# Unread matmuls at stage borders and in the recurrence of a two-block transformer kernel, with re-ordered steps around them

## The chip, the cores and the metric

The kernel runs on all 8 cores of one Trainium2 chip. Each core has five engines with instruction streams of their own, which wait for one another through semaphores: TensorE (PE, with its weight loads as PEld), VectorE (DVE), ScalarE (ACT), GpSimd (POOL) and SyncE (SP), which issues the transfers. The metric is the device time of one execution on the slowest core, in microseconds; a comparison uses the median of several executions.

## The reference

Two transformer blocks of width 1024 are applied to 1024 tokens, batch 1, in float32. The first block mixes tokens in two ways side by side, RWKV-7 on 512 channels and gated linear attention (GLA) on the other 512, and is where the change lies. Cut to that:

```python
def rwkv7_scan(r, decay, k, v, kk, b, reverse):           # 8 heads of 64, over time
    def step(S, inp):
        r_t, w_t, k_t, v_t, kk_t, b_t = inp
        sa = jnp.einsum('bhij,bhj->bhi', S, -kk_t)
        S = (S * w_t[:, :, None, :] + sa[..., None] * b_t[:, :, None, :]
             + v_t[..., None] * k_t[:, :, None, :])
        return S, jnp.einsum('bhij,bhj->bhi', S, r_t)

decay = jnp.exp(-jnp.exp(-softplus(-(w0 + tanh(w_lo) @ w_up)) - 0.5))   # one per direction
a = sigmoid(a0 + a_lo @ a_up)
kk = k * k_k / norm(k * k_k);  k = k * (1 + (a - 1) * k_a);  b = kk * a
y = rwkv7_scan(..., False) + rwkv7_scan(..., True)         # forward and backward in time
y = (group_norm(y) * ln_w + ln_b + sum(r * k * r_k) * v) * (sigmoid(g_lo) @ g_up)

z = xn @ w_in                                              # both mixers' inputs
qkv = silu(centred_dwconv(qkv, conv_w))                    # GLA: taps before, own, after
log_a = log_sigmoid(a_lo @ a_up + a_b) / 16
o = gla_chunked(q, k, v, log_a) + flipped(gla_chunked(...))
h = h + rms_norm(concat(y_rwkv, y_gla) @ w_out) ...        # then two feed-forwards, a gate,
                                                           # and the second, modulated block
```

`mod = silu(c) @ ada_w + ada_b`, a vector of 6144 values, scales and shifts the second block; the kernel calls it the modulation. Nothing in the reference corresponds to the products that the change adds: no one reads what they give.

## The kernel before

Every core owns 128 of the 1024 tokens and computes its own states: it runs the other tokens' blocks as a stream of six blocks of 128 (`SB = 6`) towards its own window of two blocks (`W`, 256 tokens). Channels lie on partitions, tokens along the free dimension. The stages follow one another, each a block of five programs, one for each engine, that ends in a barrier of all engines. On core 7 of the profiled execution they lie so:

- `gla_project` (0 to 145.4 us): 13 weight tiles of 128 output channels (`NT_G`, nine of them over a core's whole stream). A tile is split into a high and a low part (`split_high` on ScalarE L213, `split_low` on VectorE) and multiplied as high x high, high x low, low x high (`products`, L245). VectorE drains each accumulator (`drain`, L506), and the convolution's outer taps are weighed by ScalarE (`weigh`, L382 and L389), but for the last full tile, whose second taps GpSimd weighs (L467). ScalarE then applies SiLU (`shape`) and the gate (`gate`, L404). `to_end` is the suffix sum of the decays, which ScalarE exponentiates in step 10. `modulation.add` puts pieces of the modulation's multiplication on VectorE beside the tiles: `BESIDE_ATTENTION` says how many in each step.
- `gla_stream`, `gla_mix` (145.7 to 194.3): the states and the two blocks of the window; `own_scores`, `value_tokens` (L863), `scores` and `from_block` are TensorE's steps.
- `rwkv_project` (194.6 to 342.8): 14 weight tiles in the same way. The modulation's sums over partitions are groups of 32 one-column matmuls (`modulation.product`, L1109): two groups ahead of tile 0, two behind tile 13, the rest beside tiles.
- `rwkv_prepare` (343.3 to 381.6): for each of four pairs of heads TensorE makes the decay, the rate and the spread norms (L1372 to L1387), ScalarE the sigmoids (L1396 to L1408), VectorE the running sums by a masked scan (`tensor_tensor_scan`, L1438), then `kk` (L1449) and `b` (L1454), GpSimd `k` (L1466). The scan's mask `keep`, 9 x 128 columns, is loaded from the constants at the stage's start. The six bias columns of each pair are made by VectorE before the first sigmoid.
- `rwkv_mix` (382.3 to 591.1): the recurrence, ten turns of two directions and a last half turn. A turn inverts a 64 x 64 triangular matrix of each head in five levels: `level_mx` (TensorE), a mask (VectorE), `level_xx` (TensorE), a copy (ScalarE), a transpose (VectorE). Between them stand the state's steps of the turn before (`state_part`) and the front of the next turn. The order on each engine is written out by hand in `step`. Ahead of the first turn, the front of turn 0 stands alone: value transposes (L1871), beta scores, kappa scores (L1854), two groups of token transposes.
- `finish` (592.8 to 614.8): group norm, bonus and gate of the RWKV output; TensorE has four groups of four products with 256 columns (L2261), and then nothing. VectorE ends the stage.
- The back end (615.5 to 960): all the later projections (L2542), whose weights come through a ring of transfers.

The order of TensorE's steps in one turn, as it stands in the code of before:

```python
for n in levels:                       # 1 .. 5
    level_mx(t, n)                     # n == 1: also front_nv(t), front_v(f)
    if s is not None and n >= 4:
        state_part(s, n)
    level_xx(t, n)                     # waits for VectorE's mask of level n
    if s is not None and n < 4:
        state_part(s, n)
    ...                                # one front group of the next turn
```

Of the kernel before, what the change touches and what calls it, by code (L numbers as in the profile page):

```python
# [19 lines left out]
P = 128  # L20
# [7 lines left out]
CH = 64  # L28
# [139 lines left out]
def eps(core, which):  # L168
    a = CONST["eps"] * P + which
    return core.const[:, a:a + 1]  # L170

# [89 lines left out]
def gla_project(core, w, h, xn_hi, xn_lo, by_token, c, lora, zs, zw, gates, logs, keep, up, dram, modulation):  # L261
# [5 lines left out]
    with ExitStack() as ctx:  # L267
# [101 lines left out]
        def _(act):  # L369
# [5 lines left out]
            def weigh(n):  # L375
# [8 lines left out]
                if n == LAST_FULL:  # L384
                    return
# [43 lines left out]
            for s in range(2, NT_G + 3):  # L429
                if s <= LAST_FULL + 1:  # L430
                    w.split_high(act, s + 1)
                if s > LAST_FULL:
                    w.split_high(act, s + 2)
# [19 lines left out]
                if s == 10:  # L453
                    act.wait_ge(suffix, 1)
                    act.activation(to_end, to_end, ACT.Exp, scale=1 / 16).then_inc(suffix_exp, 1)

        @block.gpsimd
        def _(pool):
# [3 lines left out]
            pool.wait_ge(loaded, LOADS)  # L462
            pool.wait_ge(drained, LAST_FULL + 1)
            pool.wait_ge(blended, convs_before(LAST_FULL))
            x, t = with_halo(LAST_FULL), ORDER_G[LAST_FULL]
            for b in blocks(LAST_FULL):
                ins = pool.tensor_scalar(after[:, b], x[:, b, 2:HB], taps[:, t - 1, 1, b:b + 1], None, ALU.mult)  # L467
            ins.then_inc(after_made, 1)

        @block.vector  # L470
        def _(dve):
# [80 lines left out]
            for s in range(1, NT_G + 2):  # L552
                if 2 <= s != LAST_FULL + 2:
                    w.split_low(dve, s + 1)
                if s - 1 < NT_G:
                    drain(s - 1)
# [25 lines left out]
                if s == 9:  # L582
# [118 lines left out]
def gla_mix(core, dram_const, z, logs, state, y, spare, next_weights):  # L701
# [8 lines left out]
    with ExitStack() as ctx:  # L710
# [139 lines left out]
        def _(pe):  # L850
# [120 lines left out]
            from_block(NBLK - 1)  # L971

# [74 lines left out]
class Modulation:  # L1047
# [5 lines left out]
    BESIDE_ATTENTION, BESIDE_RWKV = [2, 1, 1, 1, 2, 3, 0, 2, 2, 1, 1, 0, 0], [2, 3, 3, 3, 3, 2, 3, 2, 3, 2, 3, 3, 0, 0]  # L1053
# [71 lines left out]
def rwkv_project(core, w, xn_hi, xn_lo, by_token, decay_in, zk, zv, zr, gate_in, dram, modulation, y_gla, gates, norms, lora_w, lora_a):  # L1125
# [5 lines left out]
    with ExitStack() as ctx:  # L1131
        def sb(name, shape):
# [14 lines left out]
            core.sem(f"rp_{x}") for x in ("mask_loaded", "loaded", "ready", "drained", "around", "half_mixed", "mixed", "tanh_made", "masked"))  # L1147
        block = ctx.enter_context(nc.Block())
# [97 lines left out]
        def _(dve):  # L1246
# [3 lines left out]
            dve.wait_ge(ready, 2)  # L1250
            for s in range(NT_R + 2):
# [20 lines left out]
                if 2 <= s < 6:  # L1272
# [5 lines left out]
                                             ).then_inc(gla_scaled, 1)  # L1278
                if s == 11:
# [7 lines left out]
            dve.wait_ge(masked, 1)  # L1287

        @block.tensor
        def _(pe):  # L1290
# [19 lines left out]
            modulation.product(pe, 0)  # L1310
            gla_norms(0)
            modulation.product(pe, 1)
            for s in range(NT_R):
# [5 lines left out]
                if s:  # L1319
# [3 lines left out]
            for g in modulation.LAST:  # L1323
                modulation.product(pe, g)


def rwkv_prepare(core, decay_in, lora, zk, cum, kk, b, dram, norms, lora_w, lora_a):
# [3 lines left out]
    with ExitStack() as ctx:  # L1331
        def sb(name, shape):
            return ctx.enter_context(nc.sbuf_tensor(f"rq_{name}", shape, F32))
        bias = sb("bias", [P, HEAD_PAIRS, SB])
        keep = sb("keep", [P, 9 * P])
        ka_rest, kk_minus = sb("ka_rest", [P, HEAD_PAIRS]), sb("kk_minus", [P, HEAD_PAIRS])
# [3 lines left out]
        DECAY_BANKS, RATE_BANKS, NORM_BANKS = 0, 4, 6  # L1340
        names = ("loaded", "ready", "decayed", "sigmoid", "rated", "rate_made", "widened", "spread", "half_biased", "biased", "kk_made", "b_made", "factor_made", "k_made", "cum_made")
# [1784 lines left out]
```

## Time and profile before

| | us |
|---|---|
| Three executions | 964.79, 959.87, 961.59 |
| Median | 961.59 |
| The profiled execution: its own time | 962.63 |
| The profiled execution: span of the slowest core (7) | 960.8 |
| Spans of cores 0 to 7 | 956.9, 952.4, 948.5, 956.7, 956.9, 951.0, 950.2, 960.8 |
| Busy on core 7: TensorE | 853.4 (89%) |
| Its weight loads | 801.3 (83%) |
| VectorE | 561.0 (58%) |
| ScalarE | 345.7 (36%) |
| GpSimd | 183.2 (19%) |

The mean clock that was granted to TensorE is 0.918 of full speed on core 7 and 0.923 to 0.936 on the others. Times in the rows count from the start of the span on the core named (core 7 where none is). A row of a timeline gives the start in us, the busy time in us, the engine, the line, the operation, output and inputs with their shapes, the number of instructions that were grouped, and in brackets the idle time ahead of it with what ended it ("<-DVE rows L506": VectorE's write of `rows` on line 506; "PEq" is TensorE's own sequencer). An f32 product of this kernel stands as two matmul instructions. A row of the windows gives the stretch, its length, the busy time of TensorE, its weight loads, VectorE, ScalarE and GpSimd (each with the number of instructions), the mean granted clock, the DMA share and GB/s.

### The profile page before, as it was taken

The page shows a single profiled execution, that of the slowest core. Times are in us where ns is not written, and L with a number is a line of the kernel's source. Part 1 is how long each engine was busy: PE and PEld are TensorE (multiplying, and loading weights), DVE is VectorE, ACT ScalarE, POOL GpSimd, SP SyncE. Part 2 cuts the span into 40 slices and gives each one's busy share as a digit, 9 for nine tenths or more (in the row PEclk, how much of TensorE's full clock was granted, in tenths as well). Part 3 has the DMA queues.
Part 4 walks back from the last instruction along what each step waited for, and adds up shares of the span by engine and source line. Part 5 has one row for each costly group of instructions (what it writes and reads, how often), then busy time and mean ns, then how long its engine had stood idle before and what let it go on. Part 6 is the DMA issues. An engine that isn't in the chain of part 4 may idle for free. (4 is left out here: it accounts for less than half of the span.)

```text
span 960.8 us, 25569 instructions; the slowest of 8 cores (948.5 to 960.8 us)
## 1 busy us (share of the span) xinstructions
PE 853.4 (89%) x11084; PEld 801.3 (83%) x11084; DVE 561.0 (58%) x1081; ACT 345.7 (36%) x786; POOL 183.2 (19%) x210
## 2 busy tenths in 40 slices
PE   5898976699999993798999997499999879999997
PEld 4798965599999962798888996499999879899996
DVE  4866975827987778356677674522220246733376
ACT  6368655522223164233333322140001231331165
POOL 0000030002224234655556610010000010000000
PEclk9999978879989976578999998799999989999999
DMA  9645412074767100000000002998887959978992
GB/s 267 176 133 154 109 45 75 3 214 124 201 189 208 42 25 15 25 4 4 4 4 5 4 4 69 320 335 298 287 267 262 308 180 249 337 261 295 251 266 69
DMA packets 112691, 146.26 MB, mean 152 GB/s; under 512 B 4738, under 2 KB 87426, under 8 KB 112580
## 3 DMA queue, kind: packets, MB, share of 16 engines
q1 hardware_dynamic: 112580, 144.63, 49.2%
q8 instruction: 88, 1.44, 0.6%
q14 instruction: 23, 0.19, 0.1%
HBM read 144.08 MB, written 0.52 MB: 151 GB/s over the span
## 5 line engine op out<-in xcount | busy, mean ns | idle before, releaser
L2542 PE MATMUL be_ps<-be_x,be_raw 128*128 128x130 f32 (+2 forms) x1792 | 205.3, 277 | 4.1 <-ACT be_x L2664 3.9
L2542 PEld LDWEIGHTS be_ps<-be_x,be_raw 128*128 128x128 f32 x1792 | 204.3, 192 | 4.8 <-issue 3.3
L245 PE MATMUL gp_acc<-xn_hi,wg_high 128*128 128x390 f32 (+1 forms) x216 | 55.0, 340 | 22.3 <-DVE wg_low L232 9.2
L1237 POOL TENSOR_TENSOR mixer<-rp_edge 128x256 f32<-128x256 f32 (+1 forms) x22 | 32.2, 1479 | 166.2 <-DVE rp_edge L258 166.2
L245 PEld LDWEIGHTS gp_acc<-xn_hi,wg_high 128*128 128x128 f32 x216 | 39.9, 206 | 26.5 <-DVE wg_low L232 9.2
L2704 ACT ACTIVATE be_gate<-be_gate_in 128x130 f32<-128x130 f32 (+1 forms) x44 | 15.7, 358 | 123.4 <-DVE be_gate_in L2861 123.3
L245 PE MATMUL rp_acc<-xn_hi,wr_high 128*128 128x390 f32 (+1 forms) x256 | 59.9, 325 | 0.0
L245 PE MATMUL rp_acc<-xn_hi,wr_low 128*128 128x390 f32 (+1 forms) x256 | 58.7, 321 | 0.0
L245 PE MATMUL rp_acc<-xn_lo,wr_high 128*128 128x390 f32 (+1 forms) x256 | 58.6, 320 | 0.0
L245 PE MATMUL gp_acc<-xn_lo,wg_high 128*128 128x390 f32 (+1 forms) x216 | 53.1, 332 | 0.0
L245 PE MATMUL gp_acc<-xn_hi,wg_low 128*128 128x390 f32 (+1 forms) x216 | 53.0, 331 | 0.0
L2791 DVE RECIPROCAL be_root<-be_root 128x130 f32<-128x130 f32 (+1 forms) x6 | 5.8, 965 | 76.1 <-ACT be_root L2639 76.1
L1854 PE MATMUL rw_ps<-rw_mx,rw_xt 64*64 64x32 f32 x1280 | 48.9, 228 | 0.9 <-issue 0.4
L1854 PEld LDWEIGHTS rw_ps<-rw_mx,rw_xt 64*64 64x64 f32 x1280 | 44.9, 144 | 4.0 <-issue 2.7
L2865 DVE TENSOR_TENSOR be_up_in<-be_ps,be_root 128x130 f32<-128x130 f32 (+1 forms) x44 | 12.9, 293 | 57.6 <-PE be_ps L2542 57.6
L245 PEld LDWEIGHTS rp_acc<-xn_hi,wr_high 128*128 128x128 f32 x256 | 44.4, 195 | 0.1
L245 PEld LDWEIGHTS rp_acc<-xn_lo,wr_high 128*128 128x128 f32 x256 | 44.0, 194 | 0.0
L245 PEld LDWEIGHTS rp_acc<-xn_hi,wr_low 128*128 128x128 f32 x256 | 43.8, 194 | 0.0
L1103 DVE SCALAR_TENSOR_TENSOR ada_parts<-ada,c,ada_parts 128x1024 f32<-128x1024 f32 x28 | 41.7, 1488 | 2.7 <-DMA ada<-in_ada 0.8
L245 PEld LDWEIGHTS gp_acc<-xn_hi,wg_low 128*128 128x128 f32 x216 | 40.0, 206 | 0.0
L245 PEld LDWEIGHTS gp_acc<-xn_lo,wg_high 128*128 128x128 f32 x216 | 39.9, 206 | 0.0
L2542 PE MATMUL be_ps<-be_inner,be_raw 128*128 128x130 f32 x352 | 39.6, 274 | 0.0
(359 smaller groups left out, 1783.8 us busy)
## 6 DMA issues: line engine op xcount, KB each, us to landing
be_raw<-in_ffn_gate SPq DMA_DIRECT2D x44, 512.0 KB, 5.4
be_raw<-in_ffn_up SPq DMA_DIRECT2D x44, 512.0 KB, 5.8
be_raw<-in_ffn_down SPq DMA_DIRECT2D x38, 512.0 KB, 7.1
ada<-in_ada SPq DMA_DIRECT2D x32, 512.0 KB, 5.0
be_raw<-in_conv_in SPq DMA_DIRECT2D x24, 512.0 KB, 5.6
rows<-in_ada SPq DMA_DIRECT2D x16, 512.0 KB, 7.4
wr_raw<-in_w_rwkv SPq DMA_DIRECT2D x14, 512.0 KB, 4.9
wg_raw<-in_w_gla SPq DMA_DIRECT2D x13, 512.0 KB, 9.3
```

The source lines that it names most:

```text
L245: mm = pe.matmul(acc[:, s % 2, b, 0:(last - first) * HB], part[:, s % 2, k], x[:, k, first * HB:last * HB], start=(k == 0 and part is self ...
L1103: dve.scalar_tensor_tensor(self.part(m), weights, self.c[:, k:k + 1], self.part(m), ALU.mult, ALU.add).then_inc(self.step, 1)
L1237: ins = pool.tensor_tensor(out_of(s, first, last), x[:, first:last, 0:BLK], x[:, first:last, 2:HB], ALU.add)
L1854: return pe.matmul(out, lhs, moving, start=start, stop=True, skip_group_check=True)
L2542: mm = pe.matmul(bank(n, columns), raw[:, piece % R, at * P:(at + 1) * P], x_of(k), start=(k == 0), stop=(k == len(tiles) - 1))
L2704: act.activation(gate[:, j % 2, cols(r)], gate_in[:, j % 2, cols(r)], ACT.Silu, **bias).then_inc(gate_made, 1)
L2791: dve.reciprocal(root[:, r % 2, cols(r)], root[:, r % 2, cols(r)]).then_inc(recip, 1)
L2865: dve.tensor_tensor(up_in[:, j % 2, columns], bank(n + 1, size), rs, ALU.mult).then_inc(up_taken, 1)
```

## The change

`keep_busy(core, pe, bank, count)` issues `count` matmuls of the constant identity (128 x 128) with the first 512 columns of the constants, f32, into a PSUM bank that no one reads at that time. It is called in ten places of TensorE's programs: in `gla_mix` 8 behind the own scores of block 0 and 4 at the end; in `rwkv_project` 3 and 5 behind the last two groups of one-column products; in `rwkv_prepare` 10 at the end; in `rwkv_mix` 6, 3 and 2 in the front of turn 0, one per level for levels 1 to 4 of turns 0 to 6 (28), ahead of `level_xx`, and 3 at the end; in `finish` 21 at the end. That is 93 products.

Beside them, work is re-ordered:

- In `gla_project`, the second taps of the last full tile go from GpSimd to ScalarE; the split of the last tile and the drains of two tiles come earlier in their engines' order, `to_end`'s exponential later in step number but ahead of `shape`, and one piece of the modulation moves from step 9 to step 8.
- In `rwkv_project`, the first two groups of one-column products move behind tiles 0 and 1, and the bias columns and rates of `rwkv_prepare` are made here, by VectorE in step 5, in a tensor that stays (`prepared`).
- In `rwkv_prepare`, 512 columns of the mask are loaded and copied to a PSUM bank, and the scans run in pieces of at most 512 columns with the mask from there. The two window products share one bank. `kk` comes ahead of the scans, the spread norms ahead of the rate on TensorE. ScalarE waits for each decay product by itself and begins with one sigmoid that nobody reads. GpSimd's multiplication waits for `b` instead of `kk`; the last pair's goes to VectorE.
- In `rwkv_mix`, the state's step stands ahead of `level_xx` and of its transposes in all levels, and half of the output of `u` ahead of ScalarE's copies.

```diff
+def keep_busy(core, pe, bank, count):
+
+    for _ in range(count):
+        pe.matmul(bank, cst(core, "ident"), core.const[:, 0:512], start=True, stop=True, skip_group_check=True)
...
-                if n == LAST_FULL:
-                    return
...
-                if s > LAST_FULL:
+                if s == LAST_FULL + 1:
                     w.split_high(act, s + 2)
...
+                if s == LAST_FULL + 1:
+                    w.split_high(act, s + 3)
...
+                if s == LAST_FULL + 2:
+                    act.wait_ge(suffix, 1)
+                    act.activation(to_end, to_end, ACT.Exp, scale=1 / 16).then_inc(suffix_exp, 1)
...
-                if s == 10:
-                    act.wait_ge(suffix, 1)
-                    act.activation(to_end, to_end, ACT.Exp, scale=1 / 16).then_inc(suffix_exp, 1)
...
-            pool.wait_ge(drained, LAST_FULL + 1)
-            pool.wait_ge(blended, convs_before(LAST_FULL))
-            x, t = with_halo(LAST_FULL), ORDER_G[LAST_FULL]
-            for b in blocks(LAST_FULL):
-                ins = pool.tensor_scalar(after[:, b], x[:, b, 2:HB], taps[:, t - 1, 1, b:b + 1], None, ALU.mult)
-            ins.then_inc(after_made, 1)
...
-                if 2 <= s != LAST_FULL + 2:
+                if 2 <= s <= LAST_FULL + 1:
                     w.split_low(dve, s + 1)
-                if s - 1 < NT_G:
+                if s == LAST_FULL + 2:
+                    w.split_low(dve, s + 2)
+                    drain(s)
+                elif s - 1 < NT_G and s != LAST_FULL + 3:
                     drain(s - 1)
...
                 if s == LAST_FULL + 1:
                     w.split_low(dve, s + 2)
+                    drain(s)
...
-                if s == 9:
+                if s == 11:
...
+                else:
+                    keep_busy(core, pe, ps_o[:, 0].rearrange("p d i t -> p (d i t)"), 8)
...
             from_block(NBLK - 1)
+            keep_busy(core, pe, ps_high[:, 0], 4)
...
+                for i in range(HEAD_PAIRS):
+                    dve.tensor_scalar(bias[:, i], forward, own_bias(core, 0)[:, i:i + 1], None, ALU.mult).then_inc(half_biased, 1)
+                for i in range(HEAD_PAIRS):
+                    dve.wait_ge(half_biased, i + 1)
+                    dve.scalar_tensor_tensor(bias[:, i], backward, own_bias(core, 1)[:, i:i + 1], bias[:, i], ALU.mult, ALU.add
+                                             ).then_inc(biased, 1)
...
+                if s == 5:
+                    prepare_biases()
...
-            modulation.product(pe, 0)
             gla_norms(0)
-            modulation.product(pe, 1)
...
-                if s:
+                if s < 2:
+                    modulation.product(pe, s)
+                else:
                     modulation.products_after(pe, NT_G + s - 1)
...
-            for g in modulation.LAST:
+            for g, count in zip(modulation.LAST, (3, 5)):
                 modulation.product(pe, g)
...
+                keep_busy(core, pe, acc[:, 0, 0], count)
...
-            sp.dma_start(keep[:, :], dram["const"][:, at:at + 9 * P]).then_inc(loaded, 16)
+            sp.dma_start(keep[:, :], dram["const"][:, at:at + KEEP]).then_inc(loaded, 16)
...
-                    rows, out = slice(CH * d, CH * d + CH), ps[:, DECAY_BANKS + 2 + d, 0:W]
-                    ins = pe.matmul(out, lora_w[rows, i], decay_in[rows, S:TT], start=True, stop=True)
-                ins.then_inc(decayed, 1)
-                if i:
-                    pe.wait_ge(rate_made, 3 * i)
-                for n in range(2):
-                    ins = pe.matmul(ps[:, RATE_BANKS + n], lora_a[:, i], lora[0:CH, n * 512:(n + 1) * 512], start=True, stop=True)
-                ins.then_inc(rated, 1)
+                    rows, out = slice(CH * d, CH * d + CH), ps[:, WINDOW_BANK, d * W:(d + 1) * W]
+                    if d:
+                        pe.wait_ge(half_decayed, i + 1)
+                    pe.matmul(out, lora_w[rows, i], decay_in[rows, S:TT], start=(d == 0), stop=True, skip_group_check=True
+                              ).then_inc(decayed if d else half_decayed, 1)
...
                 ins.then_inc(spread, 1)
+                if i:
+                    pe.wait_ge(rate_made, 3 * i)
+                for n in range(2):
+                    ins = pe.matmul(ps[:, RATE_BANKS + n], lora_a[:, i], lora[0:CH, n * 512:(n + 1) * 512], start=True, stop=True)
+                ins.then_inc(rated, 1)
+            pe.wait_ge(sigmoid, 2 * HEAD_PAIRS - 1)
+            keep_busy(core, pe, ps[:, DECAY_BANKS], 10)
...
-                act.wait_ge(decayed, i + 1)
                 for n in range(SB):
+                    if n % 3 == 0:
+                        act.wait_ge(decayed, 3 * i + n // 3 + 1)
...
+            act.activation(table[:, :], eps(core, EPS_RMS), ACT.Sigmoid)
...
+            dve.tensor_copy(ps[:, KEEP_BANK], keep[:, :]).then_inc(keep_made, 1)
+            dve.wait_ge(keep_made, 1)
...
+                for first in range(0, x.shape[1], KEEP):
+                    part = x[:, first:min(first + KEEP, x.shape[1])]
+                    ins = dve.tensor_tensor_scan(part, ps[:, KEEP_BANK, 0:part.shape[1]], part, 0.0, ALU.mult, ALU.add)
+                return ins
...
+                sum_up(cum[:, i, forward])
+                ins = sum_up(cum[:, i, backward][:, ::-1])
...
-                accumulate(i)
                 dve.wait_ge(spread, i + 1)
...
+                accumulate(i)
...
+            i = HEAD_PAIRS - 1
+            dve.tensor_tensor(zk[:, i], zk[:, i], factor[:, i], ALU.mult).then_inc(k_made, 1)
...
-            for i in pairs:
+            for i in pairs[:-1]:
                 pool.wait_ge(factor_made, i + 1)
-                pool.wait_ge(kk_made, i + 1)
+                pool.wait_ge(b_made, i + 1)
                 pool.tensor_tensor(zk[:, i], zk[:, i], factor[:, i], ALU.mult).then_inc(k_made, 1)
...
+                    if s is not None and n == 2:
+                        u_out(s, 0)
...
             front_v(0)
+            keep_busy(core, pe, ps[:, L0 + 1], 6)
...
+            keep_busy(core, pe, ps[:, L0 + 1], 3)
             pe.wait_ge(*pool_front.by("kappa", 0))
...
+            keep_busy(core, pe, ps[:, R0 + 1], 2)
...
-                    if s is not None and n >= 4:
+                    if t <= SB and n < 5:
+                        keep_busy(core, pe, ps[:, Y0], 1)
+                    if s is not None:
                         state_part(s, n)
                     if has_levels:
                         level_xx(t, n)
-                    if s is not None and n < 4:
-                        state_part(s, n)
...
             steps(step)
+            keep_busy(core, pe, ps[:, L0], 3)
...
-                    if s is not None and n >= 4:
+                    if s is not None:
                         state_part(s, n)
                     if has_levels:
                         inverse_of(t, n)
-                    if s is not None and n < 4:
-                        state_part(s, n)
...
                 mm(part(NORM, i), cst(core, "head_block"), square[:, i], i).then_inc(normed, 1)
+            pe.wait_ge(bonus_made, HEAD_PAIRS)
+            keep_busy(core, pe, ps[:, BONUS], 21)
```

The allocation of `prepared` and its passing through the calls are left out here, and so are the small functions that index it.

## Rows read from the trace of the kernel before

**Rows 1.** The page, section 2: granted TensorE clock in the 40 slices, tenths of full

```profile
PEclk9999978879989976578999998799999989999999
```

**Rows 2.** Windows of rwkv_mix, three of core 7, then two of core 2

```profile
393.70:416.61 22.91, 22.46 (x428) 21.25 (x428) 10.12 (x29) 5.32 (x17) 12.82 (x18) 0.50 0.01 3
...
416.61:528.45 111.84, 104.88 (x3338) 96.56 (x3337) 77.36 (x213) 40.02 (x121) 61.64 (x79) 0.93 0.02 4
...
456.06:473.53 17.47, 16.58 (x557) 15.13 (x557) 12.78 (x37) 6.41 (x21) 9.95 (x13) 1.00 0.02 4
...
395.80:410.66 14.86, 13.91 (x429) 12.86 (x429) 9.98 (x29) 5.32 (x17) 12.31 (x17) 0.94 0.01 4
...
410.66:517.52 106.86, 100.60 (x3337) 92.74 (x3337) 77.21 (x213) 39.85 (x121) 62.20 (x81) 0.98 0.02 4
```

**Rows 3.** TensorE's timeline at the finish, and from the chain of waits, both core 7

```profile
592.77 3.75 PE L2261 MATMUL fi_ps<-rows,const 128*128 128x256 f32 x8 [2.46 <-PEq L136]
...
615.48 16.28 PE L2542 MATMUL be_ps<-rows,be_raw 128*128 128x130 f32 x128 [12.71 <-PEq L2227]
...
642.26 114.72 PE be_ps L2542 x1024
```

**Rows 4.** Timelines of TensorE, GpSimd and ScalarE, end of gla_project

```profile
130.26 0.39 PE L245 MATMUL gp_acc<-xn_hi,wg_high 128*128 128x260 f32 x1 [3.09 <-DVE rows L506]
...
138.88 0.58 PE L245 MATMUL gp_acc<-xn_hi,wg_high 128*128 128x260 f32 x1 [3.97 <-DVE rows L506]
...
126.64 7.55 POOL L467 TENSOR_SCALAR gp_work<-gp_work,gp_taps 128x128 f32<-128x128 f32 x8 [77.48 <-DVE gp_work L492]
...
118.18 2.44 ACT L389 ACTIVATE gp_work<-gp_work,gp_taps 128x128 f32<-128x128 f32 x8
...
144.95 0.42 ACT L404 ACTIVATE rows<-rows 128x256 f32<-128x256 f32 x1 [3.42 <-DVE rows L506]
```

**Rows 5.** Timelines around rwkv_prepare, last row the DMA issues (KB, us to landing)

```profile
336.98 4.84 PE L1109 MATMUL ada_sums<-const,ada_parts 128*128 128x1 f32 x32
...
343.33 2.90 PE L1372 MATMUL rq_ps<-mixer,rows 128*128 128x384 f32 x4 [1.52 <-PEq L1131]
...
351.84 2.29 DVE L1438 TENSOR_TENSOR_SCAN rwkv_cum<-rq_keep,rwkv_cum 128x1024 f32<-128x1024 f32 x1 [3.85 <-ACT rwkv_cum L1400]
...
356.04 3.32 POOL L1466 TENSOR_TENSOR mixer<-mixer,rq_factor 128x1024 f32<-128x1024 f32 x1 [8.73 <-DVE rwkv_kk L1449]
...
357.20 4.31 DVE L1438 TENSOR_TENSOR_SCAN rwkv_cum<-rq_keep,rwkv_cum 128x1024 f32<-128x1024 f32 x1
...
376.84 1.25 DVE L1449 SCALAR_TENSOR_TENSOR rwkv_kk<-mixer,rq_kk_minus,rq_ps 128x1024 f32<-128x1024 f32 x1
...
378.13 1.22 DVE L1454 SCALAR_TENSOR_TENSOR rwkv_b<-rwkv_kk,rwkv_b 128x1024 f32<-128x1024 f32 x1
...
rq_keep<-in_const SPq DMA_DIRECT2D x1, 576.0 KB, 4.1
```

**Rows 6.** TensorE's timeline at the start of rwkv_mix

```profile
382.66 1.09 PE L1871 MATMUL rw_ps<-const,mixer 128*128 128x128 f32 x4 [10.77 <-PEq L1331]
...
386.82 1.14 PE L1854 MATMUL rw_ps<-rw_queried,rw_beta 64*64 64x64 f32 x32 [3.07 <-POOL rw_beta L1763]
...
389.73 1.13 PE L1854 MATMUL rw_ps<-rw_queried,rw_kappa 64*64 64x64 f32 x32 [1.78 <-ACT rw_v_tok L1701]
...
393.70 1.92 PE L1854 MATMUL rw_ps<-rw_x,rw_by_beta 64*64 64x32 f32 x32 [0.94 <-DVE rw_x L2103]
```

**Rows 7.** TensorE's timeline, the f32 products of 512 columns in gla_project

```profile
32.73 1.96 PE L618 MATMUL gp_side<-gp_work,const 128*128 128x512 f32 x4 [0.56 <-DVE gp_work L540]
...
34.53 0.29 PE L618 MATMUL gp_acc<-gp_work,const 128*128 128x16 f32 x2
```

**Rows 8.** TensorE's timeline, gla_mix and the start of rwkv_project

```profile
164.18 1.11 PE L863 MATMUL gm_ps_v<-const,mixer 128*128 128x128 f32 x4 [4.74 <-ACT gm_v_tok L831]
...
203.14 1.21 PE L245 MATMUL rp_acc<-xn_hi,wr_high 128*128 128x390 f32 x3
```

More of the change, by code:

```diff
@@ L1122, in take, with rwkv_project @@
         dve.wait_ge(self.taken, 1)
-def rwkv_project(core, w, xn_hi, xn_lo, by_token, decay_in, zk, zv, zr, gate_in, dram, modulation, y_gla, gates, norms, lora_w, lora_a):
+def rwkv_project(core, w, xn_hi, xn_lo, by_token, decay_in, zk, zv, zr, gate_in, dram, modulation, y_gla, gates, norms, lora_w, lora_a, prepared):
     nc = core.nc
@@ L1147, in rwkv_project @@
             core.sem(f"rp_{x}") for x in ("mask_loaded", "loaded", "ready", "drained", "around", "half_mixed", "mixed", "tanh_made", "masked"))
+        ready_rates, half_biased, biased = (core.sem(f"rp_{x}") for x in ("ready_rates", "half_biased", "biased"))
         block = ctx.enter_context(nc.Block())
@@ L1250, in _, with prepare_biases @@
             dve.wait_ge(ready, 2)
+            def prepare_biases():
+                bias, ka_rest, kk_minus = prepared_parts(prepared)
+                dve.tensor_scalar(ka_rest, core.vec[:, VEC["k_a"]:VEC["k_a"] + HEAD_PAIRS], -1.0, 1.0, ALU.mult, ALU.add)
+                dve.tensor_scalar(kk_minus, core.vec[:, VEC["k_k"]:VEC["k_k"] + HEAD_PAIRS], -1.0, None, ALU.mult
+                                  ).then_inc(ready_rates, 1)
+                forward, backward = (core.place[:, PLACE[x]:PLACE[x] + SB] for x in ("forward", "backward"))
+                for i in range(HEAD_PAIRS):
[4 more added lines that the diff above has]
+                                             ).then_inc(biased, 1)
             for s in range(NT_R + 2):
@@ L1287, in _ @@
             dve.wait_ge(masked, 1)
+            dve.wait_ge(ready_rates, 1)
+            dve.wait_ge(biased, HEAD_PAIRS)
         @block.tensor
@@ L1322, in _, with prepared_parts, own_bias, rwkv_prepare @@
                     key_norms(s - 6)
-            for g in modulation.LAST:
+            for g, count in zip(modulation.LAST, (3, 5)):
                 modulation.product(pe, g)
-def rwkv_prepare(core, decay_in, lora, zk, cum, kk, b, dram, norms, lora_w, lora_a):
+                keep_busy(core, pe, acc[:, 0, 0], count)
+def prepared_parts(prepared):
+    bias = prepared[:, 0:HEAD_PAIRS * SB].rearrange("p (i n) -> p i n", n=SB)
+    return bias, prepared[:, HEAD_PAIRS * SB:HEAD_PAIRS * (SB + 1)], prepared[:, HEAD_PAIRS * (SB + 1):HEAD_PAIRS * (SB + 2)]
+def own_bias(core, d):
+    first = VEC["decay_bias"] + d * HEAD_PAIRS
+    return core.vec[:, first:first + HEAD_PAIRS]
+def rwkv_prepare(core, decay_in, lora, zk, cum, kk, b, dram, norms, lora_w, lora_a, prepared):
     nc = core.nc
@@ L1352, in turned @@
             return a[:, :, ::-1] if len(a.shape) == 3 else a[:, :, :, ::-1]
-        def own_bias(d):
-            first = VEC["decay_bias"] + d * HEAD_PAIRS
-            return core.vec[:, first:first + HEAD_PAIRS]
         @block.sync
@@ L1732, in step @@
                                      ).then_inc(*act_level(f"x{n}_{d}"))
-                    if s is not None and n in (2, 5):
-                        u_out(s, (n - 2) // 3)
+                    if s is not None and n == 5:
+                        u_out(s, 1)
                     if n == 3 and later is not None:
```

52 lines of the change are left out of this document (18 added, 34 removed).

## The prediction

> **What bounds the kernel now.** I read the granted clock in the 40 slices first, then the windows, then the timelines at the borders of the stages. The slices show TensorE's clock at full for most of the span and low for part of slices 6 to 9, 15 to 19 and 25 to 26 [rows 1]: there it runs at 1.2 instead of 2.4 GHz. The windows show what that means. In the recurrence (rwkv_mix) core 7 ran its first turn wholly at 0.50 and took 22.91 us, of which TensorE was busy 22.46; core 2 did the same turn in 14.86 at 0.94. A later turn on core 7 took 17.47 at 1.00, of which TensorE was busy 16.58 [rows 2]. So the recurrence is bound by TensorE, with at most 0.9 us of a turn idle. The projections and the back end are bound by it as well (1024 instructions in 114.72 us without a break [rows 3]). Between the stages it waits for others: for VectorE and GpSimd at the end of gla_project [rows 4], and for all engines at block ends [rows 3, 5, 6]. rwkv_prepare is the one stage bound by VectorE.
>
> **What one unread product costs.** The trace has the same form: f32, 128x512 moving, 128x128 weights, at full clock. Each such product stands as two instructions, and four of them start within 34.53 - 32.73 = 1.80 us [rows 7], so one product is 0.90 us. At half clock I take 1.8: four products of 256 columns took 3.75 us when the finish began [rows 3], or 0.94 each. The Trainium skill (TensorE: Matmul & The Clock Gate, Back-to-back issue gap) gives 216 ns for 512 columns, measured with bf16; by it a product would cost a quarter of what I charge, and the sum would fall by an estimated 35 us, past rival 2 below. The row has the same operand type as the new products, so the row decides. The change adds 8 + 4 + 3 + 5 + 10 + 6 + 3 + 2 + 28 + 3 + 21 = 93 products, 84 us of TensorE time. What counts is how much of it lies in pauses, and what the full clock gives back. I go along core 7's execution (span 960.8, time 962.63, which is 1.0 above the median of the three runs).
>
> **gla_project: -6.4.** TensorE waited 3.09 us ahead of the 12th weight tile and 3.97 ahead of the 13th, for VectorE's drains; VectorE was held by GpSimd's eight taps, 7.55 us [rows 4]. Now ScalarE does these taps, and eight such take it 2.44 [rows 4]. The drain of gate tile 9 moves ahead of VectorE's other work, so tile 12 can start at 128.0 instead of 130.26; the split of the last tile follows the taps on ScalarE at about 129.5 to 130.6 and on VectorE to 131.4, the drain to 131.7, and tile 13 starts near 131.9 instead of 138.88 and ends at 135. VectorE's remaining work (convolution, sums, key scaling) and ScalarE's exponential with its table reload end at 138.2 and 138.6. Before, the last gate began at 144.95 [rows 4]; so the block ends 6.4 earlier. The moved modulation piece lies in a VectorE pause ahead of tile 11's split. But TensorE now idles from 135 to 139.3, as long as the pause ahead of tile 13, whose first product took 0.58 against 0.39 for tile 12's [rows 4]; I add 2 for a part of gla_stream at 1.2 GHz (bounds 0 and 5).
>
> **gla_mix and the start of rwkv_project: 0.** Eight products are 7.2 us in a pause of 4.74 [rows 8], so TensorE reaches the second value transposes 2.5 late; at full clock it makes up one, and ScalarE's and VectorE's chain goes on 1.5 later. The four unread products behind the last real one, half of them at the low clock, are 5.4, past the block's end. Against that, the two groups of one-column products move behind tiles 0 and 1 and run at full clock, and tile 0 no longer begins at half pace at 203.14 [rows 8]. By my count tile 0 begins at 200.9 with 3.5 us of one-column products still to come: 204.4, against 203.14 and 1.4 of half-clock loss. Even, the 1.5 included (bounds -2 and +3). VectorE's piece for group 2 now waits for the product behind tile 0; it had 8 us idle there.
>
> **End of rwkv_project: +4.9.** The 32 one-column instructions took 4.84, partly at half clock; at full 3.5. With 3 + 5 products (7.2) TensorE ends at 347.7, and the block border takes 0.5 as before: 348.2 instead of 343.33 [rows 5]. Nothing else is late there, so this is paid in full.
>
> **rwkv_prepare: -9.3.** Before, 343.33 to 382.66 is 39.3 [rows 5, 6]. The bias work moves into rwkv_project, where VectorE runs ahead of TensorE. VectorE's scans took 2.29 us for 1024 elements alone and 4.31 when GpSimd was multiplying (that one began at 356.04 and took 3.32 [rows 5]; the scan ended 2.1 after it): the two exclude each other. Now the mask lies in PSUM. The Trainium skill (SBUF — State Buffer, Who interferes with whom) says that only a VectorE instruction with two SBUF inputs, or in a two-port mode, contends with GpSimd; by it the new scans run free, which no row shows. I take the scan at its lone pace, 2.29 us per 1024, because the mask no longer shares a memory with what GpSimd reads and writes; the held scan is rival 3. A pair is then 1.25 + 1280 elements at 2.24 ns = 2.87 + 1.22 [rows 5] = 5.3. Mask landing (4.1 for the larger one [rows 5]) and copy end at 4.7; four pairs 21.4; the last multiplication 1.2: 27.3. TensorE's ten products start with the last pair's first sigmoids, about 20 after the block began, and end at 29. So TensorE ends last, with 1.1 for the border 30. If the scan is still held, a pair is 7.4 as before and the stage 36.6; the bounds are -10.5 and -2.7.
>
> **Start of rwkv_mix: +2.6.** The pauses were 3.07, 1.78 and 0.94 us and are filled with 5.4, 2.7 and 1.8 [rows 6]. Transposes 0.6 + 5.4 puts the beta scores at 6.0 after the block's start instead of 4.2; then 0.95 + 2.7 + 0.95 + 1.25 + 1.8: the first level at 13.65 instead of 11.04.
>
> **The turns: -4.4 and +12.5.** The first turn at full clock is 14.86, with four products 18.5, against 22.91 [rows 2]: -4.4. Turns 1 to 6 took 111.84 on core 7 at a clock of 0.93 [rows 2]. At full they are 6 x 17.47 = 104.8, plus 24 x 0.90 = 21.6; the product stands ahead of a wait for VectorE's mask, which hides some 0.35 per turn (0.9 at most, the whole idle time): 124.3, so +12.5 (bounds +9 and +14). Moving the state part ahead of the second level product changes the order, not the amount.
>
> **End of rwkv_mix, finish, first projection: +3.7.** Three products from 590.31 end at 593.0; the finish starts 1.9 later. Its 16 products, 10.0 us before, take 7.6 at full clock, so they end at 602.3, and 21 products end at 621.2. Before, the projection followed 12.71 us in which TensorE had nothing to do [rows 3]; now TensorE is late by itself. The projection starts at 621.2 instead of 615.48 and takes 128 x 0.112 = 14.3 instead of 16.28: it ends 3.7 later.
>
> **Sum.** -6.4 + 2 + 0 + 4.9 - 9.3 + 2.6 - 4.4 + 12.5 + 3.7 = +5.6: 968.2, and 1.0 less against the median: **967**. On core 2 the turns had gained little to lose: its first turn +3.6, turns 1 to 6 124.3 - 106.86 = +17.4, the rest equal: 948.5 + 18.5 = 967.0 of span, beside 966.4 on core 7. The cores should end close together.
>
> **Rivals.** (1) The other side: the loop's products cost less than their length. The turn has VectorE and ScalarE steps between the level products, and with the state part moved all TensorE work may close up. If a turn at full clock grows by 1.7 instead of 3.2, turns 1 to 6 are 115.0, the first is 16.5, and the time is 967 - 9.3 - 2 = 956. It decides from 19.2 us a turn downward. For it: the ends of matmuls are modelled, so busy time of so many small ones may hold short pauses. Against it: 16.58 of 17.47 busy [rows 2]. (2) A product takes 0.45 (its two instructions overlap): the loop saves 12.6, the end of rwkv_project 3.6, prepare 1.6, the start of the recurrence 2.6, the finish 6, gla_mix 3: 938. Against it: the 1.80 us of four [rows 7]. (3) GpSimd still holds the scans: 967 + 6.6 = 974. For it: the 4.31. (4) The clock is low when the products at a border begin, and about ten of them at the ends of rwkv_project and the finish take 1.8: 967 + 9 = 976. For it: the clock was low when the finish began.
>
> **How the numbers follow.** Forecast 0.52, rival 1 0.19, rival 2 0.07, rival 3 0.11, rival 4 0.11. The forecast's own range is 960 to 974. With rival 1 in its width (949 to 962) and without rival 2 and the far ends, 949 to 980. About 0.5% (4.8 us) is what can be told from no change: faster is rival 2, six tenths of rival 1 and a little of the forecast, 0.21; same, 957 to 966, takes two fifths of the forecast and the rest of rival 1, 0.31; slower 0.48.
>
> **What would show it.** Unread products 0.9 us apart in pairs of instructions; turns 1 to 6 near 20.7 us at a clock of 1.00; the first turn near 18.5; the first projection starting some 19 us after the finish's last real product; VectorE's scans in rwkv_prepare free of GpSimd; tiles 12 and 13 of gla_project almost joined; cores within 5 us of one another. Turns under 19.2 us, or products under 0.6 us, would prove me wrong on the fast side; a low clock at the borders on the slow side.

## The result and the profile after

The changed kernel takes 977.75 us (median of four executions) beside 961.94 for the kernel before, a ratio of 1.0154 with a 95% interval of 1.0116 to 1.0192: 1.5% slower. Executions that a lower clock on some cores made slow (one of these four, 1043.19 us; below, 3 of 6 and 5 of 8 of the new order with eight products) are left out of the ratios, here and below; where that leaves a single one, its time is given alone.

The page of the profiled execution (span 975.6 us, core 0, the slowest now), its first section and the granted clock in 40 slices:

```profile
PE 908.6 (93%) x11270; PEld 805.2 (83%) x11270; DVE 554.7 (57%) x1087; ACT 347.3 (36%) x795; POOL 169.7 (17%) x201
...
PEclk9998989799989999899999999999999989999999
```

TensorE of core 0 is busy 59 us longer than before (849.4 us there), that of core 7 53 us (853.4 to 906.3), and the clock is up almost everywhere: slices 15 to 19 and 25 to 26, low in [rows 1] (core 7), stand at 9 but for one digit. The view of the cores, three of the eight:

```profile
core 0: 975.6 us, clock 0.972
...
core 3: 966.7 us, clock 0.976
...
core 7: 968.7 us, clock 0.973
```

Core 7, which set the end before, grew by 7.9 us; core 0 grew from 956.9 to 975.6 and sets it now. The stages, worked out from the start of TensorE's first instruction in each (us; "forecast" is the prediction's step for core 7):

| stage | core 7 before | after | difference | forecast | core 0 difference |
|---|---|---|---|---|---|
| gla_project | 145.7 | 139.4 | -6.3 | -6.4 | -2.0 |
| gla_stream | 12.9 | 13.8 | +0.9 | +2 | +0.9 |
| gla_mix, rwkv_project | 184.8 | 188.3 | +3.5 | 0 + 4.9 | +3.7 |
| rwkv_prepare | 39.3 | 32.8 | -6.5 | -9.3 | -6.4 |
| front of the recurrence | 11.0 | 12.5 | +1.4 | +2.6 | +1.3 |
| turn 0 | 22.9 | 18.1 | -4.8 | -4.4 | -4.8 |
| turns 1 to 6 | 111.8 | 128.3 | +16.4 | +12.5 | +20.3 |
| turns 7 to the end | 64.3 | 64.5 | +0.2 | (+3.7 for these three) | +3.2 |
| finish | 22.7 | 25.6 | +2.9 | | +4.2 |
| first projection | 16.1 | 14.4 | -1.7 | | -2.3 |
| the rest | 329.3 | 331.0 | +1.7 | 0 | +0.5 |

The recurrence in the windows of core 7 (columns as in [rows 2]): turn 0, turns 1 to 6, turn 3, turn 1, turn 5.

```profile
386.75:404.87 18.12, 17.16 (x438) 13.35 (x437) 9.51 (x28) 5.15 (x17) 11.17 (x15) 1.00 0.01 3
404.87:533.13 128.26, 125.06 (x3384) 99.98 (x3385) 79.19 (x215) 39.89 (x122) 62.95 (x82) 0.97 0.02 4
448.91:469.45 20.54, 20.08 (x564) 16.01 (x565) 12.89 (x37) 6.44 (x21) 9.98 (x13) 1.00 0.01 3
404.87:428.36 23.49, 23.00 (x564) 18.22 (x565) 12.24 (x35) 7.14 (x22) 9.58 (x13) 0.85 0.01 3
490.15:511.64 21.49, 20.93 (x564) 16.86 (x565) 14.06 (x37) 6.55 (x21) 11.46 (x15) 1.00 0.02 4
```

Against [rows 2], turn 0 runs at 1.00 instead of 0.50. Turn 3 at full clock is 20.54 instead of 17.47: 3.07 more, with four products and the new order in it. Turn 1 still lost clock (0.85) and took 3 us more than its neighbours, and turns 5 and 6 are a microsecond longer than 3.

TensorE's timeline of core 7 in the last pair of rwkv_prepare, and VectorE and GpSimd in the third:

```profile
358.86 1.56 PE L1405 MATMUL rq_ps<-mixer,rows 128*128 128x384 f32 x4
360.35 1.45 PE L1411 MATMUL rq_ps<-mixer,rows 64*128 64x256 f32 x4
361.73 1.09 PE L1418 MATMUL rq_ps<-const,rq_by_channel 128*128 128x128 f32 x8
362.75 1.98 PE L1423 MATMUL rq_ps<-lora,rows 64*128 64x512 f32 x4
364.66 8.85 PE L176 MATMUL rq_ps<-const 128*128 128x512 f32 x20
...
351.55 2.35 POOL L1500 TENSOR_TENSOR mixer<-mixer,rq_factor 128x1024 f32<-128x1024 f32 x1 [6.09 <-DVE rwkv_b L1485]
...
352.50 2.91 DVE L1465 TENSOR_TENSOR_SCAN rwkv_cum<-rq_ps,rwkv_cum 128x512 f32<-128x512 f32 x3
...
368.72 1.22 DVE L1487 TENSOR_TENSOR mixer<-mixer,rq_factor 128x1024 f32<-128x1024 f32 x1
```

The scans of a pair (1280 elements) take 2.91 with GpSimd multiplying during the first 1.4 us, and GpSimd's multiplication 2.35 instead of 3.32 [rows 5]: they no longer hold each other. What is new is that no row of TensorE has idle time ahead of it: a pair takes it 5.8 us, the ten products follow, and they end 3.6 us behind VectorE (373.5 against 369.9).

TensorE's timeline at the finish, then VectorE's last instruction there:

```profile
597.67 1.97 PE L2299 MATMUL fi_ps<-rows,const 128*128 128x256 f32 x8 [1.64 <-PEq L136]
...
602.93 1.89 PE L2299 MATMUL fi_ps<-fi_square,const 128*128 128x256 f32 x8
604.65 18.19 PE L176 MATMUL fi_ps<-const 128*128 128x512 f32 x42
623.29 14.56 PE L2582 MATMUL be_ps<-rows,be_raw 128*128 128x130 f32 x128 [0.45 <-PEq L2265]
...
616.10 0.75 DVE L2333 SCALAR_TENSOR_TENSOR rows<-rows,place 128x512 f32<-128x512 f32 x1
```

The first group takes 1.97 instead of 3.75 [rows 3], and 21 products (0.87 us each) overrun VectorE by 6 us.

### The profile page after: what moved, and what is told of

Its sections match the earlier page's. It is cut to its first block and busy times, and to the rows that moved or that the text cites. A ratio compares the mean times of both kernels' runs of the same rounds, so it can differ in the third digit from the quotient of the medians.

```text
span 975.6 us, 25945 instructions; the slowest of 8 cores (966.7 to 975.6 us)
## 1 busy us (share of the span) xinstructions
PE 908.6 (93%) x11270; PEld 805.2 (83%) x11270; DVE 554.7 (57%) x1087; ACT 347.3 (36%) x795; POOL 169.7 (17%) x201
## 5 line engine op out<-in xcount | busy, mean ns | idle before, releaser
L251 PE MATMUL gp_acc<-xn_hi,wg_high 128*128 128x390 f32 (+1 forms) x216 | 53.8, 334 | 21.3 <-DVE wg_low L238 11.4
L251 PEld LDWEIGHTS gp_acc<-xn_hi,wg_high 128*128 128x128 f32 x216 | 38.6, 200 | 25.7 <-DVE wg_low L238 11.4
L2905 DVE TENSOR_TENSOR be_up_in<-be_ps,be_root 128x130 f32<-128x130 f32 (+1 forms) x44 | 12.9, 293 | 57.6 <-PE be_ps L2582 57.6
L1890 PE MATMUL rw_ps<-rw_mx,rw_xt 64*64 64x32 f32 x1280 | 44.3, 218 | 0.6 <-issue 0.6
L1890 PEld LDWEIGHTS rw_ps<-rw_mx,rw_xt 64*64 64x64 f32 x1280 | 41.6, 135 | 3.7 <-DVE rw_mx L2185 2.3
L176 PE MATMUL rw_ps<-const 128*128 128x512 f32 x84 | 44.6, 632 | 0.0
L2582 PEld LDWEIGHTS be_ps<-be_inner,be_raw 128*128 128x128 f32 x352 | 39.5, 190 | 0.0
```

Source lines behind the costliest of these rows:

```text
L176: pe.matmul(bank, cst(core, "ident"), core.const[:, 0:512], start=True, stop=True, skip_group_check=True)
L251: mm = pe.matmul(acc[:, s % 2, b, 0:(last - first) * HB], part[:, s % 2, k], x[:, k, first * HB:last * HB], start=(k == 0 and part is self ...
L1890: return pe.matmul(out, lhs, moving, start=start, stop=True, skip_group_check=True)
L2582: mm = pe.matmul(bank(n, columns), raw[:, piece % R, at * P:(at + 1) * P], x_of(k), start=(k == 0), stop=(k == len(tiles) - 1))
L2905: dve.tensor_tensor(up_in[:, j % 2, columns], bank(n + 1, size), rs, ALU.mult).then_inc(up_taken, 1)
```

## The experiments

Theory A: the 28 products in the loop cost their length and give nothing back, since the border products already carry the clock. Theory B: they are what holds the clock there.

**The loop's products taken out.**

```diff
-                    if t <= SB and n < 5:
-                        keep_busy(core, pe, ps[:, Y0], 1)
```

> The changed kernel without the 28 unread products inside the recurrence; everything else as in the change. Theory A (the products in the loop cost about their whole length and give little back, the border products alone carry the clock into the first turn): the first turn 15 us, turns 1 to 6 between 107 and 112 instead of 128, so 20 to 24 us less than the changed kernel: 954 to 958, faster than the kernel before. Theory B (the products in the loop are what holds the clock up there): low-clock stretches come back in the turns, the first turn above 20 us, turns 1 to 6 above 115: 964 or more.

Measured: 958.44 us, a single execution and so without an interval, beside 961.93 for the kernel before. Core 7's windows, turn 0 and turns 1 to 6:

```profile
388.21:402.29 14.08, 13.11 (x429) 12.19 (x429) 9.51 (x28) 5.16 (x17) 10.25 (x14) 1.00 0.02 4
402.29:505.62 103.33, 96.99 (x3337) 90.19 (x3337) 77.65 (x215) 39.96 (x122) 62.91 (x82) 1.00 0.02 4
```

The clock is 1.00 without the products, and 25 us are gone: 1.04 for each of 24. Of these, 3.7 were lost again in turns 7 to the end (68.25 us instead of 64.54, both at a clock of 1.00); why was not tried. On seven cores turns 1 to 6 took 103.3 to 106.4; on core 0 they took 112.7 with 30.7 us at half clock, and that core set the time (span 956.7). Core 3 came close (955.8): its turns 7 to the end took 75.0 at 0.91. For theory A, though just above its range, and with a warning: two cores of eight lost clock in the recurrence.

**Half the columns.**

```diff
-                        keep_busy(core, pe, ps[:, Y0], 1)
+                        pe.matmul(ps[:, Y0, 0:256], cst(core, "ident"), core.const[:, 0:256], start=True, stop=True, ...)
```

> The changed kernel with the products in the loop cut from 512 to 256 columns, all else as in the change. If a product in the loop costs its own length on TensorE (0.9 to 1.0 us): turns 1 to 6 about 117 us instead of 128 and the first turn 16 instead of 18, so 12 to 13 us less than the changed kernel: 963 to 967. If it costs by the interruption and not by its columns: turns 1 to 6 at 124 or more, 972 or more.

Measured: 962.66 us, ratio 1.0014 (0.9994 to 1.0035). The same windows of core 7:

```profile
389.35:406.59 17.24, 16.41 (x437) 14.20 (x436) 9.98 (x29) 5.31 (x17) 11.54 (x16) 0.93 0.01 3
406.59:523.46 116.87, 113.47 (x3386) 99.44 (x3385) 78.75 (x213) 39.83 (x121) 62.66 (x80) 0.98 0.02 4
```

103.3, 116.9, 128.3 for 0, 256 and 512 columns, with some low clock in the last two: the price goes with the columns. Turn 3, at full clock in both, takes 18.83 with 256 columns and 20.54 with 512 (16.07 here without products, 16.5 to 17.5 on the other cores): 0.43 for each further 256, which is half of a whole product's 0.87, so that nothing of it is hidden.

**No unread product at all.** All ten calls of `keep_busy` go; the re-ordering is left.

> The changed kernel without any of the 93 unread products: only the re-ordering is left. Theory A: the first turn goes back to 22.9 us at half clock on half of the cores (+8 against the kernel without loop products), and the finish and rwkv_project's ends get their slow rows back, while some 13 us of products leave the path (3.6 at the end of rwkv_prepare, 4 in gla_mix, 5 in the finish): within 4 us of the kernel without loop products, so 952 to 960. Rival (border products pay clearly): 5 us or more slower than the kernel without loop products. Other rival (they only cost): 5 us or more faster than it, 950 or less.

Measured: ratio 0.9933 (0.9906 to 0.9960), some 955.5 us: inside theory A's range, and the re-ordering alone beats the kernel before. But the first turn went back to 22.9 us on one core only, not on half of them; the others took 14.8 to 17.8. The cores differ as they did not under the products. rwkv_prepare on cores 2 and 0:

```profile
334.60:384.70 50.10, 43.36 (x80) 19.61 (x81) 23.34 (x25) 22.07 (x51) 11.19 (x9) 0.50 0.02 6
...
333.40:364.90 31.50, 24.78 (x80) 11.88 (x80) 23.00 (x25) 21.67 (x51) 11.18 (x9) 0.88 0.03 9
```

VectorE did 23 us of work in both, TensorE 43.4 and 24.8. Bound by TensorE, the stage takes 18.6 us more where the clock is at half; before the change it took 39.2 to 39.3 on all eight cores, though their mean clocks between 343 and 382 us lay from 0.68 to 0.81.

**Only the loop's products.** The border calls go, the 28 stay.

> The changed kernel with the 28 products of the recurrence and none at the borders. Theory A: turns 1 to 6 at 125 to 128 as with all of them, the first turn at half clock at first, 23 us or more; the whole 20 to 27 us above the kernel without any product. Theory B (the loop products repay themselves by the clock): within 8 us of the kernel without any.

Measured: ratio 1.0185 (1.0135 to 1.0235), 24 us above the kernel without any, as theory A has it. Core 3, turn 0 and turns 1 to 6, then turns 1 to 6 of core 4:

```profile
384.06:406.51 22.45, 21.65 (x436) 16.93 (x436) 9.88 (x29) 5.32 (x17) 12.69 (x18) 0.74 0.01 3
406.51:540.02 133.51, 130.79 (x3385) 104.36 (x3385) 79.21 (x214) 39.92 (x122) 62.82 (x81) 0.90 0.01 3
...
397.53:522.68 125.15, 121.79 (x3384) 97.52 (x3385) 79.08 (x215) 39.89 (x122) 62.98 (x82) 1.00 0.01 4
```

Core 3 and five others stood for a while at a third clock level, 0.81, of which the last section tells, so that its 0.90 doesn't show what the products do. On cores 4 and 5, without that level, the clock in turns 1 to 6 was 1.00 and 0.98. But there was little for the products to win back: without any product (the run before) cores 0 to 5 took 104.5 to 106.0 for these turns, core 0 at 0.97, while cores 4 and 5 took 125.2 and 126.9 here. Theory B falls by the time, not by the clock.

**The old order with all 93.**

> The kernel before with all 93 products added at the same places and nothing re-ordered. If the re-ordering is worth what the stage lengths of core 7 say (6 us in gla_project, 6.5 to 8 in rwkv_prepare): 12 to 15 us slower than the changed kernel, 988 to 993. Rival (the re-ordering's gain is mostly the slowest core's wait for something else, as gla_project fell by only 2 us on core 0): 980 to 985.

Measured: ratio 1.0255 (1.0221 to 1.0289), 986.5 to 987.3 us, between the two ranges: the re-ordering is worth some 9.5 us under the products, less than core 7's stages add up to. rwkv_prepare was 39.2 to 40.6 there, gla_project 144.3 to 145.4.

**Only the eight at the end of rwkv_project.** The third theory (A'), from the 50.1 us: products pay where a stage that TensorE bounds would otherwise begin at half clock.

```diff
             for g, count in zip(modulation.LAST, (3, 5)):
                 modulation.product(pe, g)
                 keep_busy(core, pe, acc[:, 0, 0], count)        # kept; all other calls removed
```

> The changed kernel with only the 3 + 5 unread products at the end of rwkv_project. Theory A' (these 8 are worth their 4 us because without them rwkv_prepare, now bound by TensorE, can run at half clock: it took 50.1 us on two cores of the kernel without products and 31.5 on three): rwkv_prepare 31 to 32 us on every core, the first turn 17 to 18, the slowest core's span 940 to 946 and the time 942 to 948. Rival (the low clock only moves on, to the end of rwkv_prepare and into the turns): the first turn 22 us or more on half of the cores, the time 950 to 957 as without any product.

Measured: ratio 0.9805 (0.9779 to 0.9831), 939.8 to 943.2 us: as theory A' says or a little below, and faster than both kernels. rwkv_prepare takes 29.7 to 29.8 on all eight cores, turn 0 between 14.9 and 17.0.

> The kernel with only the 8 products at the end of rwkv_project once more, without two waits of TensorE that had nothing behind them: within 2 us of that kernel (940 to 944), the base for the two others of this group.

Measured: ratio 0.977 (0.9723 to 0.9816), 941.3 to 943.9 us. Core 7's turn 0 and turns 1 to 6, then TensorE's timeline at the border of rwkv_project and rwkv_prepare:

```profile
380.75:397.82 17.07, 16.13 (x428) 14.87 (x428) 9.99 (x29) 5.33 (x17) 12.31 (x17) 0.80 0.02 4
397.82:502.76 104.94, 99.10 (x3338) 91.99 (x3337) 77.24 (x213) 39.84 (x121) 62.09 (x81) 0.98 0.02 4
```

```profile
333.29 1.84 PE L1112 MATMUL ada_sums<-const,ada_parts 128*128 128x1 f32 x16
334.99 4.54 PE L176 MATMUL rp_acc<-const 128*128 128x512 f32 x10
339.83 1.53 PE L1402 MATMUL rq_ps<-mixer,rows 128*128 128x384 f32 x4 [0.30 <-PEq L1134]
```

The eight products bridge the border but for 0.30 us. Turn 0 keeps some low clock (0.80) and takes 17.07, 3 more than at full; the changed kernel's, at full, takes 18.12 with its four products and has paid 1.4 in the front.

**The same eight in the old order.**

> The kernel before with only the 3 + 5 unread products at the end of rwkv_project, nothing re-ordered. If the re-ordering and the 8 products each carry a part: rwkv_prepare stays bound by VectorE and gains nothing from the clock, the 8 products cost their 4 us, the first turn comes down from 22.9 to 15 to 17 on the cores where it was slow; gla_project stays at 145: 955 to 962, so most of the gain of the kernel with only these 8 (1.95% below before) is the re-ordering's. Rival: the 8 products alone bring most of it, 946 to 951.

Measured: ratio 1.0097 (1.0051 to 1.0142), 961.2 to 973.4 us: no gain at all, one execution inside the expected range and the others above it. On core 0 rwkv_prepare stayed at 39.2 and rwkv_project grew from 148.5 to 153.1, which eats most of what turn 0 gained (17.3 instead of 22.9). So neither part makes the 2% by itself: -0.7% for the re-ordering, +1.0% for the eight, and -2.0 to -2.3% for both.

**More products toward the recurrence.**

> The changed kernel with the products at the end of rwkv_project (3 + 5), at the end of rwkv_prepare (10) and in the front of the recurrence (6, 3, 2), and none in gla_mix, the loop, the end of the recurrence and the finish. Theory A': those left out cost 4 in gla_mix, 1.5 at the recurrence's end and about 2 net in the finish, so some 7 us below the undisturbed time of the kernel without loop products (958.4): 948 to 953. Rival (the products in gla_mix or the finish pay through the clock behind them): 957 or more.

Measured: ratio 0.9935 (0.9909 to 0.9960), median 955: 2 us above the range of theory A' and below the rival's. It is 12 us slower than with the eight alone, of which the products' own length in rwkv_prepare and the front is 4.4 (32.8 and 12.5 us instead of 29.7 and 11.2). Turn 1 of cores 3 and 5, the same code:

```profile
400.56:426.89 26.33, 26.33 (x557) 25.19 (x558) 12.72 (x36) 7.07 (x22) 10.51 (x14) 0.51 0.01 2
...
401.85:418.39 16.54, 15.88 (x556) 14.79 (x557) 12.06 (x35) 7.15 (x22) 10.45 (x14) 1.00 0.02 4
```

The front's products bring turn 0 to 14.1 on both, and on core 3 the clock then falls in turn 1 and costs 10 us; so it does on cores 2, 6 and 7 (26.6 us). On cores 4 and 5 it doesn't. The products moved the low stretch; they didn't remove it.

> As the previous one, with 5 instead of 10 products at the end of rwkv_prepare and 3, 1 and 0 instead of 6, 3 and 2 in the front of the recurrence, so that they end with the pauses. Theory A': the clock stays up, rwkv_prepare takes 31.5 and the front 11.2, so 2 to 3 us less than the previous one. Rival (the long rows are what carries the clock into the first turn): the first turn 17 us or more instead of 14.2, so equal or slower.

Measured: ratio 0.9916 (0.9885 to 0.9947), 951 to 954 us. The time is 2 to 3 us below the previous one's, as theory A' had it, but not in its way: rwkv_prepare fell to 29.7 and the front to 11.2, but turn 0 was 21.5 to 21.7 on three cores and 14.9 to 16.4 on five: the rival holds on those three, and one of them sets the time.

**Two more places.**

> The changed order with the 8 products at the end of rwkv_project and the 4 at the end of gla_mix. If these 4 pay through the start of rwkv_project (10 us at half clock from 184 on without them): rwkv_project 146 to 147 instead of 146 to 150, at 2 us more in gla_mix: equal to the kernel with only the 8, within 2 us. If they only cost: 2 to 4 us slower.

> The changed order with the 8 products at the end of rwkv_project and 12 (not 21) in the finish, 10.8 us that should end with VectorE. If the finish's products pay once they don't overrun: finish to the end of the first projections 2 to 3 us shorter than in the kernel with only the 8 (the stage 21 to 22 us as before, the back end 327 instead of 329), 2 us faster. Rival: TensorE reaches them late enough to overrun still, equal.

Measured: 0.9783 (0.9742 to 0.9824) with the four of gla_mix, 0.9802 (0.9756 to 0.9849) with twelve in the finish, against 0.977 and 0.9805 without. Both are equal to the eight alone within the intervals. The four pay about for themselves, as expected: gla_mix 39.8 to 40.8 instead of 36.0 to 38.4, rwkv_project 146.3 to 147.9 instead of 146.8 to 150.7. In the finish the time is the rival's, without its reason: the twelve don't overrun, as TensorE idles 2.4 to 4.5 us between them and the projection. The first projection took 14.4 us, its time at full clock, on two cores only, 16.1 to 17.3 on the others: no gain.

## Why the prediction came out as it did

The direction and most of the mechanism were right, the size was not: +5.4 us was forecast and +15.8 measured. That is inside the whole range (949 to 980), but above the forecast's own (960 to 974). What lies above it belongs to rivals 3 and 4 (974 and 976), and neither took place: that the time fell inside the range is partly luck.

- **The price of a product** was right. 0.90 us from [rows 7]; 20 instructions in 8.85 us at the end of rwkv_prepare are 0.89 each, 42 in 18.19 are 0.87. Rival 2 falls. The Trainium skill's 216 ns for 512 columns (TensorE: Matmul & The Clock Gate, Back-to-back issue gap) is a quarter of what the trace shows for these f32 operands, as [rows 7] had it.
- **gla_project** was right on core 7 (-6.3): tiles 12 and 13 began at 128.25 and 132.43 where 128.0 and 131.9 were forecast. On core 0 it gained 2.0 only: the first product came 1.6 later there (11.4 us), and tiles 12 and 13 still waited 2.34 and 2.59 for VectorE's drains, where core 7 waited 0.86 and 1.04.
- **gla_mix and rwkv_project** came out 1.4 cheaper together than 0 and +4.9.
- **rwkv_prepare** missed by 2.8. The scans are free of GpSimd (2.91 a pair beside it, 2.87 forecast); rival 3 falls. That is as the Trainium skill says (SBUF — State Buffer, Who interferes with whom). The failed step is "four pairs 21.4" at VectorE's 5.3 a pair: I didn't sum TensorE's own pair, which is 5.8 (1.49 + 1.38 + 1.02 + 1.91 from the starts above) and bounds the stage now. So the ten products began 23.2 us into the stage, not 20. That new bound matters more than its 2 us, as it makes the stage take 50.1 us at half clock instead of 31.5.
- **The front** cost +1.4, not +2.6: its products took 9.8 us, as forecast, but the real products among them 2.7 at full clock where 3.75 was put in.
- **Turn 0** was right (-4.8, forecast -4.4).
- **Turns 1 to 6** are the largest miss on core 7, +16.4 instead of +12.5. Turn 3 took 20.54 (20.7 forecast). But "at full clock" failed for turn 1, where a half-clock stretch cost 2.9, and turns 5 and 6 are 0.95 longer each than turn 3. Rival 1 falls: none of these turns came under 19.2. Without the loop's products the same turns took 103.3, which leaves 0.92 for each of 24 once the 2.9 are taken off: the 0.35 us a turn that I hid in pauses was not hidden.
- **The end of the recurrence, the finish and the first projection** cost +1.4 instead of +3.7 (+0.2, +2.9 and -1.7). The overrun came as described, and the projection took 14.4 (14.3 forecast), but the recurrence's end cost 0.2 where 1.9 was put in, and the finish 2.9 where 3.8 was. The rest, put at nothing, took 1.7 more; why was not tried. Rival 4 falls: the clock was up at both borders.
- **The cores** are where most of the difference lies. Core 7 came to +7.9, 2.3 above its sum. I then took core 7 and core 2 for all of them and wrote that the cores would end within 5 us; they end 8.9 apart. Core 0 gained 4.3 less than core 7 in gla_project, had little clock to win in turns 1 to 6 (107.8 before, so +20.3; core 2 took +20.4 where I had worked out +17.4), and lost 2.5 more behind them. With all clocks up the end is set by whichever core has the most of these small losses, and a sum along one core is below it. Why core 0's turns 7 to 10 took 66.9, at a clock of 1.00, where others took 64.5 to 66.2 was not tried.

## What to carry to other kernels

Work that keeps an engine's clock up costs its length wherever that engine bounds the stage; here it was shown to pay only in the pause ahead of a stage that the same engine bounds, eight products of 93. (The eight behind the own scores in gla_mix and the three at the recurrence's end were never tried by themselves.) Judge it by the slowest core's time and not by the mean clock: the changed kernel has 0.97 and takes 978 us, the one with eight products has 0.95 and takes 942. When one engine's work in a stage is cut, sum the next engine's work per iteration before forecasting the new length.

## What the runs showed that was not expected

A third level of the granted clock, 0.81, in long stretches on some cores. Core 6 of the kernel without products, in rwkv_project and rwkv_prepare:

```profile
303.00:338.00 35.00, 35.00 (x217) 35.00 (x216) 23.39 (x28) 9.20 (x16) 10.13 (x8) 0.81 0.19 57
346.00:372.00 26.00, 24.36 (x73) 11.50 (x72) 19.80 (x21) 17.03 (x41) 7.05 (x3) 0.81 0.00 1
```

The first stretch is busy from end to end and moves no slower for any wait: 0.81 is the clock itself. Core 7 shows it at the same time, and core 6 set that kernel's time; six cores show it in the kernel with the loop's products alone (0 to 3, 6 and 7), cores 0 and 1 in the one with products toward the recurrence, none in the changed kernel's profile. It begins at 303 to 305 us in all of these, late in rwkv_project, ends at 462 to 464, and holds both cores of a pair. In the profiled execution of the old order with eight products it held cores 4 and 5 from 16 us on and 6 and 7 from 760. The Trainium skill (TensorE: Matmul & The Clock Gate, Part 1) describes a peak-current limiter that takes a whole die to 13/16 of the clock, 0.8125. The level agrees; that it takes the whole die doesn't, as cores 4 and 5 stayed free while 6 and 7 were held. What sets it off in one execution and not in another was not tried.

And the same instructions can leave the clock at 1.00 on one core and 0.51 on another, as turn 1 above shows: identical programs of that execution spread by 11 us over cores 2 to 7 (938.5 to 949.6), and by 22 with cores 0 and 1, which stood at 0.81 for a while (up to 960.8).
